# Masking the attention scores after the exponential, on VectorE, and a new order of some loads and fills

### What is the reference?

```python
def masked_softmax(s, mask):
    s = jnp.where(mask, s.astype(jnp.float32), NEG_INF)
    p = jax.nn.softmax(s, axis=-1)
    return jnp.where(mask, p, 0.0)
...
hn = rmsnorm(x, norm_g)
proj = hn @ w_in + b_in
kcb = compress_blocks(kv(kc), pe_k, w1_k, w2_k)
vcb = compress_blocks(kv(vc), pe_v, w1_v, w2_v)
o_cmp, p_cmp = compressed_attention(q, kcb, vcb)   # masked_softmax over 127 compressed blocks
idx = select_blocks(p_cmp, S)                      # top 8 blocks of 64 keys for each query
o_sel = selected_attention(q, kv(ks), kv(vs), idx) # masked_softmax, causal
o_win = window_attention(q, kv(kw), kv(vw))        # masked_softmax, last 512 keys
gb = jax.nn.sigmoid(g_nsa).reshape(B, S, 3, G, h, 1)
o_attn = (gb[:, :, 0] * o_cmp + gb[:, :, 1] * o_sel + gb[:, :, 2] * o_win).reshape(B, S, ATTN_WIDTH)
y_attn = (o_attn * jax.nn.silu(z_attn)) @ p_attn
y_conv = (short_conv(u, c_b, c_c, conv_w, conv_b) * jax.nn.silu(z_conv)) @ p_conv
gm = jax.nn.sigmoid(g_merge).reshape(B, S, N_BRANCHES, D)
return rmsnorm(x + (gm[:, :, 0] * y_attn + gm[:, :, 1] * y_conv) @ w_o, final_g)
```

### What does the change do?

The masks' constants turn from 0 and -30000 into the largest bf16 and 0, and VectorE applies them to the exponentials with a minimum, in place of the matmul that added them to the scores. TensorE then waits for that minimum (a cut) before it uses a masked exponential as weights. The copies of the compressed results stand ahead of the fill, with the fourth head's behind it. At the start, four x tiles are normed behind the multiplication of the tile before them, the panel of the gates goes to slot 1, and the load of the second panel of the attention gate waits on an earlier chunk. The diff with most of its context left out:

```diff
...
 NEG = -30000.0
+BIG = float(np.array([0x7F7F0000], np.uint32).view(np.float32)[0])
 EPS = 1e-6
...
 CONV_EARLY = 2
+X_BEHIND = (4, 8, 10, 12)
 Panel = namedtuple("Panel", "src slot after")
...
-    chunk(panel([win("gn", 0, 48)], 0), "gn", [(2 * qt + 1, 0, 0, 48) for qt in range(8)], "dve", gate_banks)
+    chunk(panel([win("gn", 0, 48)], 1), "gn", [(2 * qt + 1, 0, 0, 48) for qt in range(8)], "dve", gate_banks)
     group(0, own_banks, value_banks)
...
     fills.append(range(lo, len(chunks)))
-    turn = itertools.cycle([1, PANEL_POST, PANEL_POST + 1, 0] if CONV_EARLY % 2 else [0, PANEL_POST, PANEL_POST + 1, 1])
-    attended = ("za", 0, 0)
+    turn = itertools.cycle([0, PANEL_POST, 1, PANEL_POST + 1])
     for pi in range(8):
-        chunk(panel([win("za", pi)], next(turn), attended), "za", tiles(pi, own_ch), "act", late_banks)
+        chunk(panel([win("za", pi)], next(turn), ("u", 0, 2) if pi == 1 else ("za", 0, 0)), "za", tiles(pi, own_ch), "act", late_banks)
     for pi in range(CONV_EARLY):
...
+        def edge(it):
+            u, j = items[it]
+            ql = 2 * (u % 8) + 1
+            br, kt = unit_items(u)[j]
+            return "lo" if kt == ql else "hi" if br == 2 and kt == ql - 4 else None
...
             ring += [("cs", u + 1)] * cmp_at(u, j)
-            ring += [("c0", u + 1), ("c1", u + 1)] * cmp_values_at(u, j)
+            ring += [("c0", u + 1)] * cmp_values_at(u, j)
             ring += [("st", u + 1)] * sel_at(u, j)
             ring += [("o", u - 1)] * results_at(u, j)
+            ring += [("c1", u + 1)] * cmp_values_at(u, j)
         ring.append(("o", 31))
...
         sa_at = {key: n + 1 for n, key in enumerate(ring)}
+        cuts = [("cs", 0), ("item", 1)]
+        for it, (u, j) in enumerate(items):
+            cuts += [("item", it + 2)] * (it + 2 < len(items) and edge(it + 2) is not None)
+            cuts += [("cs", u + 1)] * cmp_at(u, j)
+        cut_at = {key: n + 1 for n, key in enumerate(cuts)}
...
                 ps = ring_bank(("cs", u))[0:127, 0:512].rearrange("p (h q) -> p h q", h=4)
-                mm(ps, kcbT[:, g, :], qT[:, 4 * g:4 * g + 4, qt * 128:(qt + 1) * 128], True, False)
-                mm(ps, cB[0:127, CB_ID:CB_ID + 127],
-                   cmpb[0:127, qt * 128:(qt + 1) * 128].unsqueeze(1).to_broadcast([127, 4, 128]), False,
-                   True).then_inc(s_sc, 1)
-            def cmp_values(u):
-                pe.wait_ge(s_sa, sa_at["cs", u])
-                for k, heads in (("c0", (0, 1, 2)), ("c1", (3,))):
-                    ps = ring_bank((k, u))
-                    for n, h in enumerate(heads):
-                        t = mm(ps[:, n * 161:(n + 1) * 161], ex[0:127, u % 2, h * 128:(h + 1) * 128], vcb[0:127, u // 8, :],
-                               True, True)
-                    t.then_inc(s_sc, 1)
+                mm(ps, kcbT[:, g, :], qT[:, 4 * g:4 * g + 4, qt * 128:(qt + 1) * 128], True, True).then_inc(s_sc, 1)
+            def cmp_values(u, k, heads):
+                pe.wait_ge(s_cut, cut_at["cs", u])
+                ps = ring_bank((k, u))
+                for n, h in enumerate(heads):
+                    t = mm(ps[:, n * 161:(n + 1) * 161], ex[0:127, u % 2, h * 128:(h + 1) * 128], vcb[0:127, u // 8, :],
+                           True, True)
+                t.then_inc(s_sc, 1)
...
                 select = br == 1 and selects(u) and kt != ql
-                edge = tri_lo if kt == ql else tri_hi if br == 2 and kt == ql - 4 else None
-                t = mm(ps, (kTb if br == 1 else kwT)[:, g, kt * 128:(kt + 1) * 128], rq, True, not select and edge is None)
+                t = mm(ps, (kTb if br == 1 else kwT)[:, g, kt * 128:(kt + 1) * 128], rq, True, not select)
                 if select:
                     t = mm(ps, Emat[:, kt, :], selbT[:, par, :].unsqueeze(1).to_broadcast([128, 4, 128]), False, True)
-                if edge is not None:
-                    t = mm(ps, ident, edge.unsqueeze(1).to_broadcast([128, 4, 128]), False, True)
                 t.then_inc(s_sc, 1)
...
                 br, kt = unit_items(u)[j]
-                pe.wait_ge(s_sa, sa_at["item", it])
+                if edge(it):
+                    pe.wait_ge(s_cut, cut_at["item", it])
+                else:
+                    pe.wait_ge(s_sa, sa_at["item", it])
                 a = j == 0 if br == 1 else it == sel_end[u]
...
                     score(it + 2)
-                fill(u, j)
-                values(it)
                 if cmp_at(u, j):
...
                 if cmp_values_at(u, j):
-                    cmp_values(u + 1)
+                    cmp_values(u + 1, "c0", (0, 1, 2))
                 if sel_at(u, j):
...
                     results(u - 1)
+                fill(u, j)
+                if cmp_values_at(u, j):
+                    cmp_values(u + 1, "c1", (3,))
+                values(it)
             for n, i in enumerate(of_seg("za")):
...
-            def cmp_copy(u):
+            def cmp_copy(u, k, h0, hn):
+                n = ring_no[k, u]
                 if u:
...
                     act.wait_ge(s_fw, FN * (u - 1))
-                for k, h0, hn in (("c0", 0, 3), ("c1", 3, 1)):
-                    n = ring_no[k, u]
-                    act.wait_ge(s_sc, n + 1)
-                    act.activation(out=oc[:, u % 2, h0:h0 + hn, :],
-                                   in_=psb[n % 2][:, 0:161 * hn].rearrange("p (h c) -> p h c", h=hn),
-                                   func=AF.Identity).then_inc(s_sa, 1)
+                act.wait_ge(s_sc, n + 1)
+                act.activation(out=oc[:, u % 2, h0:h0 + hn, :],
+                               in_=psb[n % 2][:, 0:161 * hn].rearrange("p (h c) -> p h c", h=hn),
+                               func=AF.Identity).then_inc(s_sa, 1)
...
             cmp_exp(0)
-            cmp_copy(0)
+            cmp_copy(0, "c0", 0, 3)
+            cmp_copy(0, "c1", 3, 1)
             item_exp(0)
...
                     item_exp(it + 2)
+                if cmp_at(u, j):
+                    cmp_exp(u + 1)
+                if cmp_values_at(u, j):
+                    cmp_copy(u + 1, "c0", 0, 3)
+                if sel_at(u, j):
+                    sel_copy(u + 1)
+                if results_at(u, j):
+                    o_copy(u - 1)
                 for i in filled(u, j):
...
                         conv_u(i)
-                if cmp_at(u, j):
-                    cmp_exp(u + 1)
                 if cmp_values_at(u, j):
-                    cmp_copy(u + 1)
-                if sel_at(u, j):
-                    sel_copy(u + 1)
-                if results_at(u, j):
-                    o_copy(u - 1)
+                    cmp_copy(u + 1, "c1", 3, 1)
             o_copy(31)
...
             for tt in range(16):
-                if tt + 1 < 16:
+                gated = tt + 1 in X_BEHIND
+                if tt + 1 < 16 and not gated:
                     normed(tt + 1)
                 gained(tt)
+                if gated:
+                    normed(tt + 1)
             dve.wait_ge(s_hn, 32)
...
             compressed_out("w1v", 1)
-            for tt in range(16):
+            for tt in range(8):
                 both_values(index["vv", tt, 0])
             dve.wait_ge(s_init, 5)
...
+            def cut(it):
+                tri = tri_lo if edge(it) == "lo" else tri_hi
+                p = pT[it % 3][:].rearrange("p (h q) -> p h q", h=4)
+                dve.wait_ge(s_sa, sa_at["item", it])
+                dve.tensor_tensor(out=p, in0=p, in1=tri.unsqueeze(1).to_broadcast([128, 4, 128]),
+                                  op=ALU.min).then_inc(s_cut, 1)
+            def cmp_cut(u):
+                p = ex[0:127, u % 2, :].rearrange("p (h q) -> p h q", h=4)
+                qt = u % 8
+                dve.wait_ge(s_sa, sa_at["cs", u])
+                dve.tensor_tensor(out=p, in0=p, in1=cmpb[0:127, qt * 128:(qt + 1) * 128].unsqueeze(1).to_broadcast(
+                    [127, 4, 128]), op=ALU.min).then_inc(s_cut, 1)
+            cmp_cut(0)
+            for tt in range(8, 16):
+                both_values(index["vv", tt, 0])
             chain(0)
+            cut(1)
             for it, (u, j) in enumerate(items):
+                if it + 2 < len(items) and edge(it + 2):
+                    cut(it + 2)
+                if cmp_at(u, j):
+                    cmp_cut(u + 1)
                 for i in filled(u, j):
...
     ident = np.eye(128, dtype=np.float32)
-    tri_lo = np.where(p[:, None] <= p[None, :], 0.0, NEG).astype(np.float32)
-    tri_hi = np.where(p[:, None] > p[None, :], 0.0, NEG).astype(np.float32)
+    tri_lo = np.where(p[:, None] <= p[None, :], BIG, 0.0).astype(np.float32)
+    tri_hi = np.where(p[:, None] > p[None, :], BIG, 0.0).astype(np.float32)
     E = np.zeros((128, 16, 128), np.float32)
...
     n = np.arange(128)
-    cmpb = np.where(16 * n[:, None] + 31 <= t_pos[None, :], 0.0, NEG).astype(np.float32)
+    cmpb = np.where(16 * n[:, None] + 31 <= t_pos[None, :], BIG, 0.0).astype(np.float32)
```

(9 more changed lines are left out.)

### Where does the old version spend its time?

The page is one execution under the profiler, slowest core; times in us unless marked ns, Lnnn a source line. Parts: engine busy times, 40 slices in busy tenths (PEclk is TensorE's granted clock), DMA queues, the critical chain, the costliest instruction groups (busy, mean ns, idle before and its releaser), DMA issues.

```text
span 2031.8 us, 32374 instructions; the slowest of 8 cores (2018.5 to 2031.8 us)
## 1 busy us (share of the span) xinstructions
PE 1926.9 (95%) x12186; PEld 1089.2 (54%) x12186; DVE 553.3 (27%) x1484; ACT 574.0 (28%) x971; POOL 201.8 (10%) x235
## 2 busy tenths in 40 slices
PE   3899699999999999999999999999999999999998
PEld 2444355566557557556444555555444444444587
DVE  3520004223323422454111332223311111111225
ACT  3321114555555554645311111111001111110013
POOL 0101111000100000000111111111111111111200
PEclk9899799999999999999999999999999999999999
DMA  8925533211411221333575665666657667667974
GB/s 211 233 31 65 61 44 42 22 22 22 43 22 22 22 21 23 43 43 43 66 95 70 82 75 71 84 73 73 83 63 83 74 72 83 72 73 83 238 97 164
DMA packets 242103, 147.89 MB, mean 73 GB/s; under 512 B 39456, under 2 KB 236448, under 8 KB 238752
## 3 DMA queue, kind: packets, MB, share of 16 engines
q0 software_dynamic: 235760, 110.50, 46.2%
q1 hardware_dynamic: 6192, 35.31, 5.0%
HBM read 247.89 MB, written 8.39 MB: 126 GB/s over the span
## 4 chain that ended last, share of the span: by engine, by line
PE 93%; DMA 3%; ACT 2%; issue 1%; DVE 1%; POOL 0%; DVEq 0%; SPq 0%; ACTq 0%; POOLq 0%
PE psum L364 92%; DMA sb_pan<-w_in 2%; ACT sb_oc L682 1%; DMA sb_KV<-xctx 1%; DMA sb_KV<-w_in 1%; PE psum L375 0%; DMA sb_R<-xctx 0%; ACT sb_pT L703 0%; ACT sb_R L611 0%; DVE sb_R L785 0%; DVE sb_hT L794 0%; ACT sb_selbT L708 0%; POOL sb_pan L1049 0%; DVE sb_hT L1015 0%; ACT L669 0%
## 5 line engine op out<-in xcount | busy, mean ns | idle before, releaser
L364 PE MATMUL psum<-sb_hT,sb_pan 128*128 128x512 bf16 (+2 forms) x4096 | 878.9, 365 | 29.2 <-DVE sb_hT L794 16.2
L364 PEld LDWEIGHTS psum<-sb_hT,sb_pan 128*128 128x128 bf16 x4096 | 400.5, 98 | 450.2 <-issue 39.4
L364 PE MATMUL psum<-sb_hT,sb_KV 128*128 128x512 bf16 (+2 forms) x2048 | 409.6, 361 | 5.0 <-DMA sb_KV<-w_in 2.9
L364 PE MATMUL psum<-sb_R,sb_KV 128*128 128x512 bf16 (+1 forms) x1328 | 318.5, 348 | 29.1 <-ACT sb_oc L682 22.0
L364 PEld LDWEIGHTS psum<-sb_hT,sb_KV 128*128 128x128 bf16 x2048 | 200.7, 98 | 210.4 <-issue 10.4
L703 ACT ACTIVATE sb_pT<-psum 128x512 bf16<-128x512 f32 x392 | 233.3, 596 | 214.8 <-PE psum L364 213.3
L622 ACT ACTIVATE sb_KV<-psum,sb_cA 128x512 f32<-128x512 f32 (+2 forms) x144 | 92.4, 642 | 690.5 <-PE psum L364 690.5
L1049 POOL DMA_DIRECT2D sb_pan<-w_in x116 | 102.6, 894 | 1019.1 <-PE psum L364 995.8
L364 PEld LDWEIGHTS psum<-sb_R,sb_KV 128*128 128x128 bf16 x1328 | 130.0, 98 | 105.2 <-issue 38.1
L364 PEld LDWEIGHTS psum<-sb_KV,sb_pT 128*128 128x128 bf16 x1728 | 133.2, 98 | 70.0 <-issue 2.2
L364 PE MATMUL psum<-sb_KV,sb_pT 128*128 128x129 bf16 x1728 | 168.8, 220 | 0.6 <-ACT sb_pT L703 0.3
(11 more groups left out here) (106 smaller groups left out, 1040.3 us busy)
## 6 DMA issues: line engine op xcount, KB each, us to landing
sb_pan<-w_in POOLq DMA_DIRECT2D x82, 512.0 KB, 7.7
sb_KV<-w_in POOLq DMA_DIRECT2D x54, 512.0 KB, 8.2
sb_R<-xctx SPq DMA_DIRECT2D x8, 1024.0 KB, 9.8
sb_KV<-xctx SPq DMA_DIRECT2D x8, 1024.0 KB, 15.3
sb_pan<-w_in POOLq DMA_DIRECT2D x32, 256.0 KB, 5.7
sb_pan<-p_conv POOLq DMA_DIRECT2D x16, 512.0 KB, 7.6
sb_KV<-p_attn POOLq DMA_DIRECT2D x16, 512.0 KB, 6.6
sb_hT<-xctx SPq DMA_DIRECT2D x8, 1024.0 KB, 13.8
```

What stands on the lines that cost most here:

```text
L364: return pe.matmul(out, lhsT=lhsT, rhs=rhs, start=start, stop=stop, skip_group_check=True)
```

### How fast was the old version?

| | |
|---|---|
| time, median of 3 runs | 2033.45 us (2033.12 to 2071.05) |
| profiled execution, its own time | 2033.32 us |
| its span, slowest core (core 1) | 2031.8 us; the cores 2018.5 to 2031.8 us |
| TensorE busy | 1926.9 us, 95% of the span |
| ScalarE busy | 574.0 us, 28% |
| VectorE busy | 553.3 us, 27% |
| chain that ended last | 93% TensorE, 3% DMA, 2% ScalarE, 1% VectorE |
| mean granted clock, slowest core | 0.989 |

### Faster or slower?

The kernel now needs 1.8% less time.

The changed kernel takes 1998.85 us (1996.87 to 2088.58) against 2033.95 us of the kernel before on the same chip, a ratio of 0.9824, 95% interval 0.9805 to 0.9844: 35 us less, where 60 had been forecast (1973 us, between 1956 and 1994). Some executions run longer on one die; ratios and comparisons leave them out, and without them the changed kernel takes 1997.5 us.

The account below looks back on a forecast made before the run. TensorE, busy 95% of the span, was taken as the bound. 2033 - 26 (mask matmuls) - 17 (copies) - 9 (x tiles) - 12 (query panel) - 2 (gated-attention panel) + 6 (cuts) = 1973 us, between 1956 and 1994.

Parts of the forecast that it names:

- Compressed results ahead of the fill: Attention loop: two ScalarE copies run under other matmuls; 17 of TensorE's 22.0 us of waiting for them should go.
- Loads and start: Start and panel loads: 9 us off the x tiles' wait, 12 off the first query panel's, 2 at the gated-attention panel.
- Removing 120 mask matmuls: Attention stage: 120 mask matmuls leave TensorE at 0.22 us each, saving 26 us.
- The charge for late cuts: Attention stage: some cuts wait in VectorE's queue behind selection chain or finish; 6 us charged against the gains.
- The 2.6 us of slack: Attention stage: time a cut has to hide in between an exponential's end and its reading, 2.6 us.
- The strongest way to the other side: Attention stage: cuts wait nearly everywhere, 36 us instead of 6, giving 2003 us; chance of within 2%: 0.10.

### Why was the prediction wrong?

The main cause of the measured outcome: the cuts, VectorE's minimum on a masked exponential, came late in VectorE's queue and stopped TensorE. (The loop has 32 units, one key group by one query tile each, of 4 to 21 items of 128 keys; for the next unit VectorE runs a selection chain of 15 short steps, and at a unit's end a finish that scales and adds up its results.) Leaving the cuts out altogether, and the masks with them, took the changed kernel from 1997.5 to 1971.7 us, so they cost about 26 us where 6 had been charged. That used up what moving the masks from TensorE to VectorE, the largest forecast gain, was to bring: with the masks put back into matmuls and all else of the change kept, the kernel took 1992.8 us, less than with the move. The 35 us come from the rest: the loads and the start alone took the kernel from 2033.6 to 2010.6 us (23 us), and the new order of compressed values, selection and results, with the masks still in matmuls, shortened the attention loop by another 17.7 us (668.0 to 650.3).

Which move gets the credit depends on what is already in place. With the new loads and the old order, moving the masks to VectorE did pay: the loop went from 668.0 to 660.3 us and the kernel from 2010.6 to 2001.8. Singly the two moves take 7.7 and 17.7 us off the loop, together 13.7 (at the cores' median). Of the 11.7 us that are missing, 5.4 are a longer wait for the compressed cuts (10.2 us against 4.8 with the old order, on the slowest cores) and 4.1 are TensorE's longer busy time (619.7 against 615.6 us at the median), mostly from stretches at half clock.

- **Compressed results ahead of the fill: right.** Forecast 17 us; measured 17.7 in the loop with the masks in matmuls, with TensorE's wait for their copies down from 22.0 to 1.2 us. The selection and the finished results moved ahead of the fill with them, so the 17.7 us are those of the whole new order.
- **Loads and start: right in sum.** Forecast 9 us at the x tiles, 12 at the gates and 2 at the attention gate, 23 in all; measured 23 with these changes alone. The parts differ. TensorE's wait for multiplied x tiles fell by 11 us (16.2 to 5.2), but its wait for normed ones rose by 5.5 (25.2 to 30.7), so the work behind the x tiles began about 4 us earlier (6 with the loads alone), not 9. The stage of the gates shrank by 12 us (19.6 to 7.4, medians of the cores). The query projection behind it shrank by about 2: TensorE was granted 0.74 of its clock in the 11 us behind the long wait before, 0.97 in the first 18 us of that stage now. What follows the attention loop became 3 us shorter.
- **Removing 120 mask matmuls, forecast 26 us: a little too large.** With the masks left out altogether the loop fell from 650.3 to 631.0 us, by 19.3. TensorE's busy time fell by 23.8, but 4.5 us came back as idle time, among it the waits for the selection, which grew from 4.8 to 6.5 us, and those for the copies, from 1.2 to 2.2.
- **The charge for late cuts, 6 us: the step that failed.** They cost about 26 us. The mechanism was named rightly (VectorE works in order; the selection chain in units of 13 items, the finish of the unit before for the compressed cuts), the size was not. The 2.6 us of slack between an exponential and its use had been read in one stretch, after the selection chain had ended. In units of 13 items a cut began 3.3 to 5.5 us after its exponential had ended, behind a chain of 4.2 us and, in the worst one, behind convolution steps as well, which the prediction did not name. Of the 23 us that cuts cost the loop, 21 lie in the first, second and fourth unit of each group (4, 8 and 9 us); in the fifth to seventh units they cost nothing. With the same cuts moved out of the chain's and the finish's way in VectorE's order, and nothing else changed, the kernel took 1982.6 us.
- **A cost the sum did not have: the clock.** With the cuts, stretches of the loop ran at half clock: 17 us on the slowest core, 7 to 14 on the others, none without the cuts. On the slowest core TensorE's busy time in the loop was 622.6 us against 615.2 without cuts, 7.4 us more for the same matmuls. The other 17.1 us by which the loop was longer there match its waits for cuts (17.0).
- **The strongest way to the other side** was cuts late nearly everywhere, 0.3 us at each of 120, 36 us, giving 2003 us. The measured time came near it, but by another way: on the slowest core 11 cuts of the loop stopped TensorE, for 0.3 to 3.3 us each, and the half clock added the rest.

The ledger: 17.7 + 23 + 19.3 us of gains are 60, where the forecast before any charge was 66, and the cuts took about 25 back (23.3 in the loop at the cores' median of 654.3 us, 1.3 beside the first values, a stage of 28.5 us without cuts and 29.8 with them); the sum closes within 2 us. What stays open is how far the wait for the selection, 6.5 us without cuts against 5.0 before for its copy, could be had back by placing it behind the fill; that was not tried alone. Open, too, is why some waits were followed by half clock and others of the same length were not.

### What carries over to other kernels?

Work taken from the bottleneck engine and put on an engine that is 27% busy is free only where that engine's queue is free at that moment: read, unit by unit, what stands ahead of the new instruction in program order and how long that takes, not the engine's share of the span. A short step that the bottleneck waits for goes between the pieces of a long dependent chain; here that order alone was worth 16 us. Price each half of a combined change by itself and beside the other: the largest single term of this one brought 8 us of the loop with the old order and cost 4 with the new one.

### What did the runs show of the hardware?

- A wait of TensorE inside a dense stretch can cost twice: behind one of 1.88 us the engine ran at half clock, and four matmuls of 512 columns took 1.89 us instead of 1.03. It need not: behind an equal wait in the last group the granted clock stayed at 1.00.
- VectorE's minimum of 128x512 bf16 values against a broadcast 128x128 mask took 0.42 us, seven tenths of the exponential ahead of it (0.60 us).
